# Extra TensorE products placed around the column sums of three norm chains

**Trace summary.** The page is one execution under the profiler, slowest core; times in us unless marked ns, Lnnn a source line. Parts: engine busy times, 40 slices in busy tenths (PEclk is TensorE's granted clock), DMA queues, the critical chain, the costliest instruction groups (busy, mean ns, idle before and its releaser), DMA issues. The chain is left out here.

```text
span 1819.2 us, 26540 instructions
## 1 busy us (share of the span) xinstructions
PE 1640.1 (90%) x10764; PEld 1395.4 (77%) x10764; DVE 1151.9 (63%) x1222; ACT 972.5 (53%) x1147; POOL 49.2 (3%) x148
## 2 busy tenths in 40 slices
PE   6998889856999996987775999999999999999995
PEld 4997456655999995985565888888888888888884
DVE  3881431145444334345735788889897989889895
ACT  2542422256333335233644777767776777677774
POOL 2320100000000000000000000000000000000000
PEclk8998899878999997998986999999999999999998
DMA  9715669472554434222020899999999999999991
GB/s 328 219 47 189 234 228 383 146 202 70 159 143 128 150 116 140 94 93 105 7 87 21 305 366 364 348 320 354 362 359 313 351 363 353 342 331 361 359 352 69
DMA packets 260573, 421.23 MB, mean 232 GB/s; under 512 B 12166, under 2 KB 125007, under 8 KB 260431
## 3 DMA queue, kind: packets, MB, share of 16 engines
q1 hardware_dynamic: 258656, 415.74, 66.6%
q10 hardware_dynamic: 1788, 3.70, 0.6%
HBM read 414.34 MB, written 5.07 MB: 231 GB/s over the span
## 5 line engine op out<-in xcount | busy, mean ns | idle before, releaser
L2560 DVE TENSOR_TENSOR w_lo_late<-raw,w_hi_late 128x2048 fp32r<-128x2048 f32 x264 | 600.6, 2288 | 93.7 <-ACT w_hi_late L2492 92.2
L2492 ACT ACTIVATE w_hi_late<-raw 128x2048 fp32r<-128x2048 f32 x264 | 505.3, 1918 | 172.9 <-PE bank L353 172.9
L351 PE MATMUL bank<-w_hi_late,hg_hi 128*128 128x512 f32 (+1 forms) x768 | 290.6, 378 | 1.0 <-DVE w_lo_late L2560 0.5
L353 PE MATMUL bank<-w_hi_late,hg_lo 128*128 128x512 f32 (+1 forms) x768 | 286.3, 373 | 0.0
L352 PE MATMUL bank<-w_lo_late,hg_hi 128*128 128x512 f32 (+1 forms) x768 | 286.0, 372 | 0.0
L272 DVE TENSOR_TENSOR w_lo_main<-raw,w_hi_main 128x2048 fp32r<-128x2048 f32 (+1 forms) x50 | 112.3, 2249 | 119.4 <-ACT w_hi_main L265 119.4
L351 PEld LDWEIGHTS bank<-w_hi_late,hg_hi 128*128 128x128 f32 x768 | 144.9, 189 | 31.5 <-DVE w_lo_late L2560 7.2
L353 PEld LDWEIGHTS bank<-w_hi_late,hg_lo 128*128 128x128 f32 x768 | 144.8, 189 | 25.6
L352 PEld LDWEIGHTS bank<-w_lo_late,hg_hi 128*128 128x128 f32 x768 | 145.0, 189 | 24.0
L351 PE MATMUL bank<-w_hi_late,act_hi 128*128 128x512 f32 x352 | 138.5, 393 | 0.0
L353 PE MATMUL bank<-w_hi_late,act_lo 128*128 128x512 f32 x352 | 137.3, 390 | 0.0
(11 more groups left out here) (463 smaller groups left out, 2887.9 us busy)
## 6 DMA issues: line engine op xcount, KB each, us to landing
raw<-in_moe_w_gate SPq DMA_DIRECT2D x88, 1024.0 KB, 6.9
raw<-in_moe_w_up SPq DMA_DIRECT2D x88, 1024.0 KB, 7.2
raw<-in_moe_w_down SPq DMA_DIRECT2D x88, 1024.0 KB, 7.3
ada_delta<-in_ada_w SPq DMA_DIRECT2D x40, 1024.0 KB, 8.4
raw<-in_gdn_w_in SPq DMA_DIRECT2D x16, 1024.0 KB, 7.9
raw<-in_ffn_w_gate SPq DMA_DIRECT2D x22, 512.0 KB, 4.0
raw<-in_ffn_w_up SPq DMA_DIRECT2D x22, 512.0 KB, 5.2
ada_start<-in_ada_w SPq DMA_DIRECT2D x8, 1024.0 KB, 16.6
```

Source lines behind the costliest of these rows:

```text
L351: pe.matmul(out, w_hi, x_hi, start=start, stop=False)
L353: return pe.matmul(out, w_lo, x_hi, start=False, stop=stop)
L2492: act.activation(k.w_hi[:, m % SPL, :], k.raw[:, m % RAW, :], ACT.Copy).then_inc(k.hi_ready, 1)
L2560: dve.tensor_tensor(k.w_lo[:, m % SPL, :], k.raw[:, m % RAW, :], k.w_hi[:, m % SPL, :], ALU.subtract).then_inc(k.raw_split, 1)
```

**Timings so far.**

| | first chain | second chain | third chain |
|---|---|---|---|
| product L715 starts, takes (two parts) | 419.29, 0.81 us | 680.14, 0.81 us | 939.03, 0.81 us |
| first VectorE step of the Renewal, L642 | 423.87 us | 688.49 us | 943.61 us |
| first column sum, L591 | 426.73 us | 691.35 us | 946.46 us |
| the 16 parts of the column sums, start to end | 6.78 us | 7.48 us | 7.64 us |
| ScalarE's logarithm, L607 | 434.06 us | 699.39 us | 954.66 us |
| TensorE's next product | 440.51 us | 705.84 us | 962.44 us |

**Reference program.**

```python
def _rmsnorm(x, g):
    xf = x.astype(jnp.float32)
    y = xf * lax.rsqrt(jnp.mean(xf * xf, axis=-1, keepdims=True) + NORM_EPS)
    return (y * g.astype(jnp.float32)).astype(x.dtype)

# after each mixer, then after each channel mixer
x = x + gt_m * _rmsnorm(y, p['post_mix_g'][l])
h = _rmsnorm(x, p['pre_ffn_g'][l]) * (1 + sc_f) + sh_f
```

**Change tried.**

`warm` issues products of a split weight slab's first 128 columns with 512 of its columns, into bank 5, whose result nobody reads. A Renewal with residual puts 24 of them ahead of the column sums, 2 ahead of each sum after the first, and 12 behind the last. `mixed_phase` puts 8 ahead of its single sum, behind a wait until bank 5 has been emptied. The two projection blocks wait until their first slab has been split before the Renewal. TensorE works in program order.

```diff
+    def warm(self, pe, slab, count):
+
+        w = self.w_hi[:, slab % SPL, :]
+        for _ in range(count):
+            pe.matmul(self.ps[5][:], w[:, 0:P], w[:, 0:512], start=True, stop=True)
...
     def pe(self, pe):
         k, sig = self.k, self.k.sig
         if self.residual:
+            k.warm(pe, self.slab, 24)
             for kt in range(KT):
+                if kt:
+                    k.warm(pe, self.slab, 2)
                 pe.wait_ge(sig["squared"].sem, self.squared0 + kt + 1)
                 pe.matmul(k.ps[6][:, 0:T], k.ones[:], k.squares[:, kt % 2, :], start=(kt == 0),
                           stop=(kt == KT - 1)).then_inc(sig["part"].sem, 1)
+            k.warm(pe, self.slab, 12)
...
             dense_tiles(k, pe, n0, n_slabs, n_k, x_hi, x_lo, k.ps[0:6], bank_free)
+            pe.wait_ge(emptied, emptied0 + 6)
+            k.warm(pe, n0 + n_slabs - 1, 8)
             pe.wait_ge(sig["summed"].sem, summed0 + KT - 1)
...
+                pe.wait_ge(k.raw_split, n0 + 1)
                 renewal.pe(pe)
...
+            pe.wait_ge(k.raw_split, n0 + 1)
             renewal.pe(pe)
```

More of the change, by code:

```diff
@@ L568, with __init__ @@
 class Renewal:
-    def __init__(self, k, gain, scale, shift, hi=None, lo=None, residual=True, known=None):
+    def __init__(self, k, gain, scale, shift, hi=None, lo=None, residual=True, known=None, slab=None):
+        self.slab = slab
         self.k, self.gain, self.scale, self.shift, self.hi, self.lo = k, gain, scale, shift, hi, lo
@@ L2759, in build @@
                 ffn_up_phase(k, h_hi, h_lo, a_hi, a_lo, Renewal(k, k.gain("pre_ffn", 0), k.mod_tiles(0, SC_F), k.mod_tiles(0, SH_F),
-                                                                h_hi, h_lo, known=rstd_x))
+                                                                h_hi, h_lo, known=rstd_x, slab=k.first["ffn_up"]))
             mixed_phase(k, k.first["ffn_down"], 12, [8, 8, 6], a_hi, a_lo, k.mod_tiles(0, GT_F), k.gain("post_ffn", 0))
@@ L2781, in build @@
             copy_phase(k, k.first["kv_w"], 4, [KT], h_hi, h_lo, k_new,
-                       renewal=Renewal(k, k.gain("kv"), kv_scale, kv_shift, h_hi, h_lo, known=rstd_x))
+                       renewal=Renewal(k, k.gain("kv"), kv_scale, kv_shift, h_hi, h_lo, known=rstd_x, slab=k.first["kv_w"]))
             value_phase(k, h_hi, h_lo, k.yT, v_new, logf, past_logf, f_cols, neg_rows, past_k, k_past, caches_in)
@@ L2793, in build @@
             mixed_phase(k, k.first["w_o"], 4, [KT], h_hi, h_lo, k.mod_tiles(1, GT_M), k.gain("post_mix", 1))
-        renewal_phase(k, Renewal(k, k.gain("pre_ffn", 1), k.mod_tiles(1, SC_F), k.mod_tiles(1, SH_F), known=rstd_x))
+        renewal_phase(k, Renewal(k, k.gain("pre_ffn", 1), k.mod_tiles(1, SC_F), k.mod_tiles(1, SH_F), known=rstd_x, slab=k.first["moe"] - 1))
         squares.close()
```

**After the run.** Slower: a run takes 0.67% more time than it did.

The changed kernel takes 1834.28 us, the median of six runs (1831.10 to 1838.09), against 1820.74 us for the kernel before, also of six (1816.81 to 1825.75). The ratio is 1.0067, with a 95% interval of 1.0049 to 1.0084: slower by about 12 us (9 to 15). The profiled execution took 1836.22 us and its span is 1834.5 us, 15.3 us more than before.

What follows compares the result with a forecast made beforehand. The prediction took the chains to be bound by one dependent sequence, not TensorE's throughput: 4.5, 3.8 and 3.7 us more, 12 us in all, less 1 us coming back, gave 1832 us, range 1825 to 1838.

Steps and rivals of the forecast that it cites:

- What limits a chain: In the chains: one dependent sequence from squares to normed tiles is the limit, and TensorE products ahead of a sum join it.
- The price of one product: Each added product of 512 columns on TensorE: 0.23 us at full clock, 0.46 us at half clock.
- How long the lead runs at half clock: 24 products before the first chain's first sum: 3 us for the first 6 or 7, 4.0 us for the rest.
- The pairs and the sums: First chain's further sums: some 0.5 us each plus 0.46 us in front; seven times 1.0 and a last 0.8.
- The 8 products ahead of the single sum: Ahead of the single sum in `mixed_phase`: the 8 products fit its wait.
- What comes back: After the logarithm: about 4 us stay idle, most restarts stay slow, a fast one saves at most 1.5 us; 1 us in all.
- The way to no slowdown: Clock never falls through the chains: sums 7 us later, both projections save 1.4 us, router nearly 6 us; ends at 1820 us.

**Why the prediction was right.**

**What limits a chain.** The prediction said that the chains are bound by one dependent sequence, and that TensorE, which works in order, puts everything ahead of a sum into it. The runs bear that out. Products ahead of the sums are the main cause of the measured slowdown. The 24 leading ones held the first column sum back: from VectorE's first step to the first sum the three chains took 23.4 us together instead of 8.6, 14.8 us more, out of 15.3 us by which the profiled span grew. With 48 leading products this stretch grew by another 16.5 us and the kernel took 1856.05 us. The pairs, two products ahead of each further sum, cost as well: with them alone the chains took 7.9 us more than before, and the kernel 1829.68 us against 1823.82 us. With no product ahead of a sum and 26 behind the last one it took 1821.16 us, where the kernel before took 1822.29 us in the same comparison.

**The price of one product.** Estimated at 0.23 us at full clock from the pace of narrower products; the doubled lead measured 16.5 us / 72 = 0.23 us. The Trainium skill, in "TensorE: Matmul & The Clock Gate", section "Back-to-back issue gap", has a formula for the isolated gap by which 512 columns would take an estimated 0.216 us at full clock; the measured 0.23 us decides.

**How long the lead runs at half clock.** This term was mis-sized. The prediction took 3 us of half clock for each lead of 24 products, from one ramp of the kernel before, and so 7.0 us until the first sum. By the granted clock of the leads (0.64, 0.79 and 0.65 over 8.4, 7.0 and 8.2 us) it was 6.0, 2.9 and 5.7 us, and the first sum came 8.3, 6.9 and 8.2 us after VectorE's first step. So the chains grew by 5.9, 3.8 and 4.9 us, 14.5 in all, not by 4.5, 3.8 and 3.7, 12 in all. The second chain, where the ramp was of the assumed size, came out as forecast. Why the ramps differ is not shown. The Trainium skill says in the same page, section "What's actually happening", that "the default state is throttled, and activity releases the throttle"; the trace agrees, with 0.50 in the first 1.5 us of all three leads and 1.00 in the sums behind them.

**The pairs and the sums.** Forecast were sums 1.0 us apart and 7.8 us from the first to the logarithm; measured were 1.00 and 7.75 us. Over the three chains that is 23.25 us, hardly less than the 23.57 us before: the sums alone at full clock take 18.25 us, as the kernel without the pairs showed, and the pairs use up the some 5 us so won.

**The 8 products ahead of the single sum.** They were to fit its wait, and did: ahead of the first chain the sum starts 0.10 us after the end of the addition that it waits for (420.72 to 420.82), and 0.05 us before the change (419.24 to 419.29).

**What comes back.** The prediction took 1 us in all, since the idle time behind the 12 products would let the clock fall again. The profile shows no gain in these places: the first 6 us or so of the two projections ran at a mean clock of 0.72 and 0.55 (0.78 and 0.70 before), and the router's logits at 0.50, in 8.78 us against 8.77. In the first 6.3 us of the second projection 25 products started where it had been 31, so there time was lost. Both misses, on the lead and here, made the forecast too low: it added some 11 us, and the profiled span grew by 15.3 us. That the timed difference, about 12 us (9 to 15), comes nearer to it is in part luck of the runs. The way to no slowdown that was named, a clock that never falls, did not happen with 12 products; with the idle time nearly filled the projections started at 1.00, the logits took 5.63 us, and with nothing ahead of the sums the kernel took 1818.24 us against 1823.82 us.

**What to carry to other kernels.**

Work added only to keep an engine's clock up costs all of its time beyond the engine's idle time there when it stands, in program order, ahead of something that a chain waits for; it cost nothing here where the engine would still have been waiting when it ended. So count the idle time in front of each wanted instruction, and fill nearly all of it but no more: here about 2.9 us stood ahead of the first sum and 6.9 to 8.3 us of products were put there, while 6.5 us (7.8 in the third chain) stood between the logarithm and the next product and only 2.7 us were filled. How much is left idle matters: with 26 products behind the third chain's sums 2.4 us stayed idle and the router's logits ran at half clock, with 33 it was 0.85 us and they started at full clock. The Trainium skill's page "TensorE: Matmul & The Clock Gate", section "Why this matters for your kernels", advises keeping idle gaps between bursts of products short; these runs bear that out for products behind the sums (with 26 of them, clock 1.00 in the first 6.5 us of both projections), while those ahead brought the clock to 1.00 in the sums and still cost more than that gave.

**What the runs showed of the hardware.**

In the changed kernel the clock fell after TensorE had resumed. It was 1.00 through the 6.5 us that end at 447.9, of which 3.76 us were idle; the first product of the projection took 0.39 us, and from 448.47 the same product took 0.47 us, at half clock (0.50 was granted from 448.5 to 449.5). Products of only 8 columns feel the clock as well: the router's 48 logit products took 8.77 us at 0.50 in the kernel before, and 5.63 us at a mean of 0.81 when 33 products behind the third chain's sums let them begin at full clock.
